# Stick-breaking attention: sigmoids and a reversed product scan with queries on partitions, in place of logarithms and suffix matmuls

### Which function is being tuned?

```python
def stick_breaking_attention(h, w_qkv, w_o):
    ...
        z = jnp.einsum('bhqd,bhkd->bhqk', qb, k).astype(jnp.float32) * scale
        q_pos = bi * Q_BLOCK + jnp.arange(Q_BLOCK, dtype=jnp.int32)
        valid = k_pos[None, :] < q_pos[:, None]
        log_beta = jax.nn.log_sigmoid(z)
        log_1m = jnp.where(valid, log_beta - z, 0.0)
        tail = lax.cumsum(log_1m, axis=3, reverse=True) - log_1m
        a = jnp.where(valid, jnp.exp(jnp.where(valid, log_beta + tail, 0.0)), 0.0)
        return jnp.einsum('bhqk,bhkd->bhqd', a.astype(v.dtype), v)
    ...
    return o @ w_o
```

### Which lines change?

The scores are computed with queries on the partitions, one row of up to 512 keys for each block of 128 queries. VectorE adds a strict causal mask to the diagonal blocks in PSUM; ScalarE takes the sigmoid of the negated scores and of the scores; VectorE runs a product scan over each row from its end to its start and multiplies the result, moved by one element, with the second sigmoid. TensorE transposes the ten 128 x 128 blocks of each head back to keys on partitions, into the banks of the scores, and ScalarE and VectorE copy them out for the value matmuls. The suffix matmuls, the logarithms and GpSimd's masks go. The scores' matmuls of the two heads alternate. The key projection and the value matmuls share bank 6 instead of bank 7 and bank 6 alone; the value projection is split around the second head's transposes; the last pair has three parts of the output projection in it.

```diff
         "causal": np.where(k[None, :] <= k[:, None], 0.0, MASKED),
-        "negtri": -(k[:, None] >= k[None, :]).astype(f32), "negbelow": -(k[:, None] < k[None, :]).astype(f32),
+        "strict": np.where(k[None, :] < k[:, None], 0.0, MASKED),
         "before": (k[:, None] < k[None, :]), "ones": np.ones((P, P)),
...
-        sp = [cut("att", [BW]) for _ in range(2)]
-        aw = [cut("att", [BW]) for _ in range(2)]
+        om = [cut("att", [BW]) for _ in range(2)]
+        be = [cut("att", [BW]) for _ in range(2)]
...
         def out_bank(l, g):
 
-            return 7 if l == 1 and g == 3 else g % 4
+            return g + 4 if l == 1 and g in (2, 3) else g % 4
+
+        def z_parts(s, t):
+
+            yield t[s][:, 0:512], bank(3 * s)
+            yield t[s][:, 512:BW].rearrange("p (a n) -> p a n", a=2), banks[:, 3 * s + 1:3 * s + 3, 0:384]
...
-            def b_pair(j):
-                for s in range(2):
-                    wait(b_raw[s], j * 2 + 2)
-                    for o, _ in BK:
-                        eng.affine_select(out=sp[s][:, o:o + P], in_=sp[s][:, o:o + P], pattern=[[1, P]],
-                                          compare_op=ALU.is_gt, fill=0.0, base=0,
...
             def b_pair(j, b, nxt):
                 for s in range(2):
-                    eng.wait_ge(b_z[s], j + 1)
-                    own.done(eng.activation(sp[s][:, 0:512], bank(3 * s), ACT.Abs))
-                    own.done(eng.activation(sp[s][:, 512:BW].rearrange("p (a n) -> p a n", a=2),
-                                            banks[:, 3 * s + 1:3 * s + 3, 0:384], ACT.Abs))
-                    own.settle()
-                    own.done(eng.activation(sp[s], sp[s], ACT.Exp, scale=-1.0))
-                    own.settle()
-                    eng.activation(sp[s], sp[s], ACT.Ln, bias=1.0).then_inc(b_ln[s], 1)
+                    eng.wait_ge(b_mask[s], j * 3 + 3)
+                    for to, z in z_parts(s, om):
+                        eng.activation(to, z, ACT.Sigmoid, scale=-1.0).then_inc(b_om[s], 1)
+                    for to, z in z_parts(s, be):
+                        eng.activation(to, z, ACT.Sigmoid).then_inc(b_be[s], 1)
                 if nxt is not None:
                     eng.wait_ge(q_ps, HEADS_A + nxt + 1)
                     eng.mul(qT[1 - b][:, :], bank(7), 0.125).then_inc(b_qT, 1)
+                    eng.wait_ge(k_ps, HEADS_A + nxt + 1)
+                    eng.copy(kT[1 - b][:, :], bank(6)).then_inc(b_kT, 1)
                 for s in range(2):
-                    eng.wait_ge(b_r[s], j + 1)
-                    eng.activation(aw[s][:, 0:512], bank(3 * s), ACT.Exp).then_inc(b_ex[s], 1)
-                    eng.activation(aw[s][:, 512:BW].rearrange("p (a n) -> p a n", a=2),
-                                   banks[:, 3 * s + 1:3 * s + 3, 0:384], ACT.Exp).then_inc(b_ex[s], 1)
-                    if s == 0 and nxt is not None:
-                        eng.wait_ge(k_ps, HEADS_A + nxt + 1)
-                        eng.copy(kT[1 - b][:, :], bank(7)).then_inc(b_kT, 1)
+                    eng.wait_ge(b_tp[s], j + 1)
+                    eng.copy(om[s][:, 0:512], bank(3 * s)).then_inc(b_aT[s], 1)
                 eng.wait_ge(b_pv, j + 1)
-                eng.copy(oT[:, bass.ds(j, 1), :], bank(6)).then_inc(b_oT, 1)
+                eng.copy(oT[:, bass.ds(j, 1), :], bank(6 if nxt is not None else 5)).then_inc(b_oT, 1)
...
             def b_pair(j, b, nxt):
-                def parts(s):
-                    yield sp[s][:, 0:512], bank(3 * s)
-                    yield sp[s][:, 512:BW].rearrange("p (a n) -> p a n", a=2), banks[:, 3 * s + 1:3 * s + 3, 0:384]
                 for s in range(2):
-                    eng.wait_ge(b_ln[s], j + 1)
-                    for u, z in parts(s):
-
-                        eng.scalar_tensor_tensor(out=u, in0=z, scalar=0.0, in1=u, op0=ALU.max,
-                                                 op1=ALU.add).then_inc(b_raw[s], 1)
-
-                    eng.wait_ge(b_sp[s], j * 4 + 4)
-                    for kb in (2, 1, 0):
-                        n = BK[kb + 1][1]
-                        a, c = BK[kb][0] + P, BK[kb + 1][0]
-                        ins = eng.tensor_tensor(sp[s][:, a:a + n], sp[s][:, a:a + n], sp[s][:, c:c + n], ALU.add)
-                        ins.then_inc(b_acc[s], 1)
-                        if kb > 0:
-                            eng.wait_ge(b_acc[s], j * 3 + 3 - kb)
+                    eng.wait_ge(b_z[s], j + 1)
+                    for z, n in ((banks[:, 3 * s, 384:512], 0), (banks[:, 3 * s + 1:3 * s + 3, 256:384], 2),
+                                 (banks[:, 3 * s + 2, 128:256], 0)):
+                        m = strict.unsqueeze(1).to_broadcast([P, n, P]) if n else strict
+                        eng.tensor_tensor(z, z, m, ALU.add).then_inc(b_mask[s], 1)
+                for s in range(2):
+                    eng.wait_ge(b_om[s], j * 2 + 2)
+                    for o, n in BK:
+                        row = om[s][:, o:o + n][:, ::-1]
+                        own.done(eng.tensor_tensor_scan(row, row, iota[:, 0:1].to_broadcast([P, n]), 1.0, ALU.mult, ALU.add))
+                    own.settle()
+                    eng.wait_ge(b_be[s], j * 2 + 2)
+                    eng.tensor_tensor(be[s][:, 0:BW - 1], be[s][:, 0:BW - 1], om[s][:, 1:BW], ALU.mult).then_inc(b_a[s], 1)
+                for s in range(2):
+                    eng.wait_ge(b_tp[s], j + 1)
+                    eng.tensor_copy(om[s][:, 512:BW].rearrange("p (a n) -> p a n", a=2),
+                                    banks[:, 3 * s + 1:3 * s + 3, 0:384]).then_inc(b_aT[s], 1)
                 if nxt is not None:
                     eng.wait_ge(v_ps, HEADS_A + nxt + 1)
                     eng.tensor_copy(vv[1 - b], bank(7).rearrange("p (i d) -> p i d", i=NT)).then_inc(b_vv, 1)
...
-            def b_proj(j, b, half, what):
-                if what == 0:
-                    eng.wait_ge(aw_in[b], (half + HEADS_A // 2) * 48 + 48)
-                    if not (isinstance(j, int) and j == 0):
-                        eng.wait_ge(b_vv, j)
-                    project_T(2, headw[:, b, 0, :, :], bank(7)).then_inc(q_ps, 1)
-                if what == 1:
+            def b_projq(j, b, half):
+                eng.wait_ge(aw_in[b], (half + HEADS_A // 2) * 48 + 48)
+                eng.wait_ge(b_vv, j)
+                project_T(2, headw[:, b, 0, :, :], bank(7)).then_inc(q_ps, 1)
+
+            def b_projk(j, b):
+                if not (isinstance(j, int) and j == 1):
+                    eng.wait_ge(b_oT, j - 1)
+                project_T(2, headw[:, b, 1, :, :], bank(6)).then_inc(k_ps, 1)
+
+            def b_projv(j, b, tiles):
+                if tiles[0] == 0:
                     eng.wait_ge(b_qT, j + 1)
-                    project_T(2, headw[:, b, 1, :, :], bank(7)).then_inc(k_ps, 1)
-                if what == 2:
-                    eng.wait_ge(b_kT, j + 1)
-                    project_rows(2, headw[:, b, 2, :, :], 7, range(NT)).then_inc(v_ps, 1)
+                last = project_rows(2, headw[:, b, 2, :, :], 7, tiles)
+                if tiles[-1] == NT - 1:
+                    last.then_inc(v_ps, 1)
 
             ZAT = [(0, 0), (1, 0), (2, 0), (2, 256)]
 
-            def zs(s, kb, a=0):
-                bk, c = ZAT[kb]
-                return banks[:, 3 * s + bk, c + a:c + BK[kb][1]]
-
-            def b_scores(j, b, s):
-                if s == 0:
-                    eng.wait_ge(b_qT, j + 1)
-                    eng.wait_ge(b_kT, j + 1)
-                if not (isinstance(j, int) and j == 0):
-                    eng.wait_ge(b_ex[s], j * 2)
+            def zs(s, r, a=0, n=None):
+                bk, c = ZAT[r]
+                return banks[:, 3 * s + bk, c + a:c + (BK[r][1] if n is None else a + n)]
+
+            def b_scores(j, b):
+
+                eng.wait_ge(b_qT, j + 1)
+                eng.wait_ge(b_kT, j + 1)
+                for r in range(NT):
+                    i = NT - 1 - r
+                    for s in range(2):
+                        if not (isinstance(j, int) and j == 0) and r == 0:
+                            eng.wait_ge(b_aT[s], j * 2)
+                        last = eng.matmul(zs(s, r), qT[b][64 * s:64 * s + 64, P * i:P * i + P],
+                                          kT[b][64 * s:64 * s + 64, 0:P * (i + 1)], start=(r != 3), stop=True,
+                                          skip_group_check=True)
+                        if r == NT - 1:
+                            last.then_inc(b_z[s], 1)
+
+            def b_turn(j, s):
+
+                eng.wait_ge(b_a[s], j + 1)
                 for kb in range(NT):
-
-                    last = eng.matmul(zs(s, kb), kT[b][64 * s:64 * s + 64, P * kb:P * kb + P],
-                                      qT[b][64 * s:64 * s + 64, P * kb:SEQ], start=(kb != 3), stop=False,
-                                      skip_group_check=True)
-                last.then_inc(b_z[s], 1)
-
-            def b_suffix(j, s):
-
-
```

(71 more changed lines are left out.)

### Where does the old version spend its time?

One profiled execution on the slowest core, in us unless ns is written; L12 is line 12 of the kernel. 1 busy time (PEld: TensorE's weight loads), 2 busy tenths in 40 slices (PEclk: granted clock), 3 DMA queues, 4 the chain that ended last, 5 costly groups with the idle time before them and its releaser, 6 DMA issues.

```text
span 1793.0 us, 22941 instructions
## 1 busy us (share of the span) xinstructions
PE 1512.4 (84%) x8978; PEld 894.2 (50%) x8978; DVE 354.6 (20%) x736; ACT 292.1 (16%) x563; POOL 240.6 (13%) x535
## 2 busy tenths in 40 slices
PE   7899999889877777778899999997998777777771
PEld 6566564555444444444766666545554444444430
DVE  4445453420000000000312112115000000000003
ACT  2222221101100000000143334200110000000001
POOL 2000000021211111111001101101121111111111
PEclk9999999999999999999999999998999999999996
DMA  8212412569999999996721124025999999999994
GB/s 253 57 36 70 175 47 85 197 239 414 416 416 416 416 415 415 416 416 282 258 71 36 35 76 181 0 94 195 407 415 415 415 415 416 416 416 416 416 380 161
DMA packets 141916, 485.02 MB, mean 271 GB/s; under 512 B 13272, under 2 KB 62504, under 8 KB 107040
## 3 DMA queue, kind: packets, MB, share of 16 engines
q1 hardware_dynamic: 127280, 461.91, 65.1%
q0 software_dynamic: 11200, 17.17, 2.7%
q10 hardware_dynamic: 3376, 5.11, 0.8%
HBM read 479.41 MB, written 23.59 MB: 281 GB/s over the span
## 4 chain that ended last, share of the span: by engine, by line
PE 50%; DMA 42%; DVE 3%; SPq 2%; ACT 1%; issue 1%; POOL 0%; ACTq 0%; POOLq 0%; DVEq 0%
DMA up_w<-in_moe_w_up 28%; DMA RB<-in_moe_w_up 12%; PE banks L1149 11%; PE banks L1432 8%; PE banks L1155 6%; PE banks L1250 6%; PE banks L1447 3%; PE banks L1342 2%; PE banks L1166 2%; PE banks L1331 2%; PE banks L1210 1%; PE banks L1346 1%; PE banks L1144 1%; PE banks L1359 1%; PE banks L1230 1%
## 5 line engine op out<-in xcount | busy, mean ns | idle before, releaser
L1432 PE MATMUL banks<-gate_w,headw 128*64 128x256 f32 x1440 | 164.8, 381 | 46.7 <-DMA gate_w<-in_moe_w_gate 45.2
L1447 PE MATMUL banks<-down_w,headw 128*64 128x512 f32 x720 | 166.1, 602 | 44.2 <-ACT headw L688 34.9
L1019 DVE TENSOR_TENSOR headw<-headw,banks 128x256 f32<-128x256 f32 x66 | 27.8, 422 | 887.4 <-PE banks L1432 887.4
L1432 PE MATMUL banks<-up_w,headw 128*64 128x256 f32 x1440 | 164.7, 381 | 41.9 <-DMA up_w<-in_moe_w_up 41.9
L1149 PE MATMUL banks<-RA,headw 128*128 128x512 f32 x448 | 198.8, 597 | 0.0
L535 POOL DMA_INDIRECT y<-headw x66 | 67.1, 1017 | 766.9 <-ACT headw L693 752.9
L1432 PEld LDWEIGHTS banks<-gate_w,headw 128*64 128x64 f32 x1440 | 108.2, 137 | 119.4 <-issue 45.5
L1432 PEld LDWEIGHTS banks<-up_w,headw 128*64 128x64 f32 x1440 | 100.5, 137 | 104.0 <-DMA up_w<-in_moe_w_up 56.9
L1149 PEld LDWEIGHTS banks<-RA,headw 128*128 128x128 f32 x448 | 83.0, 190 | 103.4 <-issue 102.5
L1155 PE MATMUL banks<-headw,RA 128*128 128x128 f32 x1024 | 122.1, 279 | 0.0
L1155 PEld LDWEIGHTS banks<-headw,RA 128*128 128x128 f32 x1024 | 118.2, 194 | 3.6 <-issue 2.7
(11 more groups left out here) (188 smaller groups left out, 1412.1 us busy)
## 6 DMA issues: line engine op xcount, KB each, us to landing
gate_w<-in_moe_w_gate SPq DMA_DIRECT2D x45, 2048.0 KB, 29.6
up_w<-in_moe_w_up SPq DMA_DIRECT2D x45, 2048.0 KB, 29.0
down_w<-in_moe_w_down SPq DMA_DIRECT2D x45, 2048.0 KB, 29.9
att<-in_moe_w_gate SPq DMA_DIRECT2D x21, 2048.0 KB, 29.9
RB<-in_moe_w_up SPq DMA_DIRECT2D x21, 2048.0 KB, 29.2
RA<-in_moe_w_down SPq DMA_DIRECT2D x21, 2048.0 KB, 29.8
headw<-in_a_w_qkv SPq DMA_DIRECT2D x24, 512.0 KB, 6.2
headw<-in_b_w_qkv SPq DMA_DIRECT2D x24, 512.0 KB, 6.3
```

Of the source, the lines that this page charges most:

```text
L1019: eng.tensor_tensor(hh[b], sg[b], bank(4 + b, FF // 2), ALU.mult).then_inc(S.hh, 1)
L1432: last = eng.matmul(banks[CAP * hf:CAP * hf + CAP, m + b, 0:256], xgT[b][:, k % 4, k // 4, :], w[:, k, 256 * hf:256 * hf + 256], start=(k ...
L1447: last = eng.matmul(banks[CAP * hf:CAP * hf + CAP, 6 + b, :], hT[b][:, q % 2, CAP * (q // 2):CAP * (q // 2) + CAP], wd[:, q, 512 * hf:512 ...
```

### What were the times without the change?

| | before |
|---|---|
| median of 3 runs | 1790.48 us (1789.97 to 1790.92) |
| profiled execution, its own time | 1794.93 us |
| its span in the profile | 1793.0 us |
| granted TensorE clock, mean | 0.981 |
| busy: TensorE, VectorE, ScalarE, GpSimd | 84%, 20%, 16%, 13% |
| chain that ended last | PE 50%, DMA 42%, DVE 3%, ACT 1% |
| all pairs of the stick-breaking stage | about 899 to 1163 us of the span |

### What happened to the run time?

Faster: a run takes 3.0% less time than it did.

| | before | after |
|---|---|---|
| median of 4 runs | 1790.7 us | 1736.8 us (1735.21 to 1737.59) |
| ratio, with its 95% interval | | 0.9698 (0.9687 to 0.971) |
| span of the profiled execution | 1793.0 us | 1735.6 us |
| busy: TensorE, VectorE, ScalarE, GpSimd | 84%, 20%, 16%, 13% | 84%, 24%, 15%, 12% |
| score matmuls of the first pair begin | 898.9 us | 894.8 us |

The kernel is 53.9 us faster. The two profiled executions differ by 57.4: 4.1 of it lies ahead of the first pair, 44.4 in seven pairs (239.9 to 195.5 us), 8.1 from the start of the last pair to the end of the output projection (73.2 to 65.1) and 0.8 behind. The 4.1 us are not the change's: that point moves from run to run (other kernels with all of the old code up to there reached it at 894.5 to 896.1 us, kernels with the changed code at 894.4 to 897.5).

What follows compares the result with a forecast made beforehand. TensorE was taken to bound the stage: a pair goes 34.3 - 6.9 + 2.7 - 1.5 = 28.6 us, and 7 x 5.7 + 7 = 47 us saved gives 1743 us, between 1734 and 1757.

Steps and rivals of the forecast that it cites:

- TensorE bounds the stage: Stick-breaking stage: the chain of waits through one whole pair of heads, 34.26 us, is TensorE end to end.
- The suffix matmuls are worth 6.9 us a pair: Stick-breaking stage: TensorE loses the suffix matmuls, 12.6% and 7.6% of 34.26 us, so 6.9 us a pair.
- Twenty transposes cost 2.7 us: Each pair: TensorE gains 20 transposes, 2.7 us, scaled from four that took 0.53 us.
- The alternated scores take 2.4 us for 3.96: Each pair's score matmuls: alternating heads in different partition halves overlap, so 2.4 us for 3.96, 1.5 less.
- The other engines stay hidden: From scores to first transposes: head 0 ready after some 7 us, head 1 after 12, against TensorE's 14 and 19.
- the two guesses of 2 and 3.3: VectorE's scans between scores and transposes: 2 us, or 3.3 us at double cost an element.
- The last pair gains 7 us: Last pair: three parts of the output projection fill some 4 us of TensorE waits; 7 us taken off.
- The sum: Whole kernel: 5.7 us less in each of seven pairs plus 7 for the last, 47 us in all.

### Why the prediction held, and where its terms were off

The main cause: TensorE's own work set the time of seven of the eight pairs of heads before and after, and the change takes work from it. A pair of heads fell from 34.26 to 27.92 us. Leaving all but 128 columns a head of the suffix matmuls out of the old kernel, with every step of the other engines kept (and the layer's result scaled to almost nothing, so that the wrong weights leave the routing of the experts alone), by itself brought it from 1790.5 to 1753.0 us. In the changed kernel about 3 us more of VectorE work a head on the path to the weights left the pair at 27.93 us, with head 0 ready 12.1 us after the pair's start, later than the 10.5 us of the old kernel. So it was not a shorter chain between the engines that paid, although that chain changed most to the eye. The order of TensorE's work had its part: with the second projection ahead of the first transposes there is slack, which the old kernel lacked: in it the shorter scores alone gave 0.26 of 1.6 us a pair.

Step by step:

- **TensorE bounds the stage.** Right in seven pairs: the chain of waits through them is TensorE before and after. In the last pair TensorE also waits, 4.0 us before and 2.3 after.
- **The suffix matmuls are worth 6.9 us a pair.** Right as the work that goes. Yet that they are gone is worth its full price only together with another part of the change: in the old kernel with 6.48 us of them left out, the pair fell by 5.0 us, because query, key and value projections share one PSUM bank and TensorE then stands still twice, 0.67 us each, for ScalarE's copies. The change puts the key projection in another bank and lets the query and key projections run through in 13.93 us. The prediction counted the two projections as cover for the weights, but had no term for the copies.
- **Twenty transposes cost 2.7 us.** Mis-sized: 2.18. It was scaled up from a group of four that took 0.53 us; ten in a row take 1.09 us, 0.11 each, so about 0.1 us of the 0.53 was something else, probably the changeover to the next matmuls.
- **The alternated scores take 2.4 us for 3.96.** Right in the mechanism, and 2.36 in size, but the size was partly luck: it was inferred from two 384-column matmuls that took 0.85 us in alternation for 1.19 in turn, and in that proportion 3.96 us give 2.8, not 2.4. Put back in the changed kernel, the order head after head made the pair 1.61 us longer. The Trainium skill (TensorE: Matmul & The Clock Gate, Part 3: Packing small matmuls — row/col tiling) says that small matmuls on different tiles of the array can run concurrently; the trace agrees, with 2.36 us for the two heads alternated against 3.96 in turn.
- **The other engines stay hidden.** Right, with room. After the scores, head 0's weights were ready in 6.7 us (forecast 7) where TensorE came after 13.9, and head 1's in 11.1 (forecast 12) against 18.6. The scans cost 2.14 ns an element, twice a tensor operation's 1.04, and so 3.0 us a head, between the two guesses of 2 and 3.3. The Trainium skill (DVE: opcode table, instruction layouts, handler registers and perf-mode slots, section 6, Datapath and trigger behaviour) says that the built-in scan runs at half throughput; the trace agrees.
- **The last pair gains 7 us.** Near: 8.1, from 73.2 to 65.1 us up to the end of the output projection. The 7 stood there without a sum, beside the 4 us of waits that three parts of the output projection were to fill. Only 1.7 of the 8.1 are shorter waits; 6.4 are TensorE's smaller work. The parts do count: with one of them in place of three between the pair's steps it was 70.9 us. Of that loss 2.9 us are lost cover, and 3.0 are that TensorE's clock fell after a wait of 3.1 us, which the prediction had no term for.
- **The sum.** 47 us were forecast and 53.9 measured. The trace finds 7 x 6.34 + 8.1 = 52.5 in the stage, so the terms missed 4.5 us a kernel on the pairs (0.64 a pair, 0.5 of it the transposes and 0.1 the scores) and 1 on the last pair. Behind the stage the two traces differ by 0.8 us only, so the gain carried over as forecast. The remaining 1.4 us are within what the interval of the ratio leaves open (51.9 to 56.0 us).

Not foreseen: how near to its edge the old kernel stood. Head 0's sums were ready about 10.5 us after the start of the pair, and TensorE came for them at 11.0. Alternating the scores alone took 1.6 us of work from TensorE and gave 0.26 us a pair (34.26 to 34.00) and 1787.5 us in all, because TensorE then waited for the chain of ScalarE, VectorE and GpSimd. In the changed kernel, which has two projections ahead of the first transposes and not one, the same edit is worth 1.6. What was not tried is the new formulation in the old order of work. There head 0's weights would be ready 9.1 us after the pair's start and TensorE would come at 9.4, an estimate from the two traces: just in time, so what the new order was worth by itself stays open.

### What carries over to other kernels?

Price a change by the engine that the chain of waits names in that stage, item by item, and check apart from this when each input is ready against when that engine comes for it: with slack on every input the sum for a pair held to 2.5% (28.6 us forecast, 27.92 measured) and its gain to 10% (5.7 and 6.34), without it most of an item can vanish (1.6 us of matmuls gave 0.26). Matmuls that look like work only may also be the cover for a copy out of a shared PSUM bank; who takes them out should give the bank's users separate banks or put other work there. An experiment that leaves work out of a model with routing has to keep the later stages' data sane, or be read by its stage alone.

### What did the runs show of the hardware?

- In three altered kernels TensorE waited 3.1 to 3.6 us in the last pair, and a granted clock of 0.50 to 0.52 followed, the lower level of 1.2 GHz, for some microseconds: once when two parts of the output projection had been moved out of the pair, once behind more VectorE work, and once when the suffix matmuls were left out. A wait of 0.6 us in the changed kernel, and one of 2.6 us in the last pair of the old one, were followed by 1.00. The matmuls behind each fall took 2.0 to 3.0 us more than at the full clock. The Trainium skill (TensorE: Matmul & The Clock Gate, Part 1: The HAM clock gate (the "warmup" mystery)) says that an idle array is put at half clock; the traces agree, with 4.55 us for value matmuls that take 2.33 at full clock. The old kernel's clock behind its wait of 2.6 us:

```profile
1160.00:1163.00 3.00, 2.23 (x17) 1.27 (x14) 0.00 (x0) 0.59 (x1) 0.00 (x0) 1.00 0.00 0
```

- A scan on VectorE took 2.14 ns an element, reversed and in place, against 1.04 for tensor operations; both had about 0.12 to 0.16 us fixed.
- A float32 transpose of 128 x 128 took 0.11 us of TensorE, half of a float32 matmul of the same shape (0.22 for its two records).
